# Activation requests shared by two engines, with the opening, the scan loads and the hand-over to retention rearranged

## What was changed

- In `project_first` the first three tiles are normalised ahead of the first weights, and turned into three pairs of PSUM banks (`turned_in`), so that TensorE doesn't wait between them for the banks to be read.
- In `heads_and_recurrence` SyncE requests the high half of an activation tile and ScalarE the low half, after it has evicted the tile before it in that buffer. The next part's weights are requested by ScalarE in eight pieces, one each tile, and no longer by SyncE in one. The recurrent group's rows (`xb`, `gate`) come in four pieces, spread over tiles, and at other tiles than before; the gates' weights too. The load of a k tile for the backward state stands behind that of the activations, one tile nearer to its use.
- Retention's second tile (q, k, v, and its backward state) is loaded in the last part of `heads_and_recurrence`, into a memory `turned_` that is held over three stages and is used for other tiles (`junk`, `zt`, `k_rot`, `q_rot`) before.

```diff
@@ -142,6 +142,10 @@
             for r in range(len(RUNS)):
                 for ct in range(CT):
                     slot(r, ct)
+
+        def turned_in(t, half):
+
+            return ps[2 * t + half if t < 3 else half]
         def taken(eng, e):
@@ -225,7 +229,7 @@
...
-                                 ps[half][:].rearrange("p (k t) -> p k t", k=4)).then_inc(hi, 1)
+                                 turned_in(t, half)[:].rearrange("p (k t) -> p k t", k=4)).then_inc(hi, 1)
                 def take(r, ct):
@@ -247,12 +251,13 @@
                 squares(0)
                 squares(1)
+                squares(2)
                 for k in range(KC):
                     wait(act, w_ld[k % 4], 16 * (k // 4 + 1))
                     act.copy(w_hi[:, k, :], raw[:, k % 4, :]).then_inc(w_hi_ok, 1)
                     if k < 3:
                         high(k)
-                    if k in (1, 3, 5):
+                    if k in (3, 5):
                         squares(2 + k // 2)
                 columns = [(io["conv_w"][k], par[:, :, k]) for k in range(CONV)]
...
@@ -320,12 +325,13 @@
                 dve.wait_ge(g_ld, 16)
                 normed(0)
                 normed(1)
+                normed(2)
                 for k in range(KC):
                     if k < 3:
                         low(k)
                     wait(dve, w_hi_ok, k + 1)
                     dve.tensor_tensor(w_lo[:, k, :], raw[:, k % 4, :], f(w_hi[:, k, :]), ALU.subtract).then_inc(w_lo_ok, 1)
-                    if k in (1, 3, 5):
+                    if k in (3, 5):
                         normed(2 + k // 2)
...
@@ -344,10 +350,11 @@
                 def turn(t):
                     wait(pe, hn, t + 1)
-                    wait(pe, hi, 2 * t)
-                    wait(pe, lo, 2 * t)
+                    if t >= 3:
+                        wait(pe, hi, 2 * t)
+                        wait(pe, lo, 2 * t)
                     for k in range(KC):
-                        last = pe.transpose(ps[k // 4][:, (k % 4) * P:(k % 4 + 1) * P], ht[t % 2][:, k * P:(k + 1) * P], ident[:])
+                        last = pe.transpose(turned_in(t, k // 4)[:, (k % 4) * P:(k % 4 + 1) * P], ht[t % 2][:, k * P:(k + 1) * P], ident[:])
                     last.then_inc(tr, 1)
                 def project(r, ct, k):
...
         y_hi, y_lo = mem.sb("p2_y_hi", [P, TP], F32R), mem.sb("p2_y_lo", [P, TP], F32R)
         m = [f(y_hi[:]), f(y_lo[:])]
         y = i_[1]
-        rope, k_rot, k_tmp = [mem.sb(f"p2_rope{b}", [P, 192]) for b in range(4)], [mem.sb(f"p2_k_rot{b}", [P, HALF]) for b in range(3)], mem.sb("p2_k_tmp", [P, HALF])
+        rope, k_rot, k_tmp = [mem.sb(f"p2_rope{b}", [P, 192]) for b in range(4)], [turned_[:, b * HALF:(b + 1) * HALF] for b in range(3)], mem.sb("p2_k_tmp", [P, HALF])
         vb, state = [vg_a[:, b * HALF:(b + 1) * HALF] for b in range(2)], [state_a] + [mem.sb(f"p2_state{b}", [P, HALF]) for b in range(1, 4)]
-        faded, q_rot = mem.sb("p2_faded", [P, HALF]), [mem.sb(f"p2_q_rot{b}", [P, HALF]) for b in range(3)]
+        faded, q_rot = mem.sb("p2_faded", [P, HALF]), [turned_[:, b * HALF:(b + 1) * HALF] for b in range(3, 6)]
         w, par, lam = channels
@@ -467,22 +474,22 @@
             @block.sync
             def _(sp):
-                def load_t(n):
+                def load_t(n, first=False):
                     b = n % R
                     sp.dma_start(f(t_hi[b][:].rearrange("p k t -> p (k t)")), dr["ht"][tile(n), 0]).then_inc(t_ld[b], 16)
-                    sp.dma_start(f(t_lo[b][:].rearrange("p k t -> p (k t)")), dr["ht"][tile(n), 1]).then_inc(t_ld[b], 16)
-
-                def load_weight(j):
-                    cols = bass.ds(D + COLUMN[j] * HALF, HALF)
-                    sp.dma_start(raw, io["w_in"].rearrange("(k p) c -> p k c", p=P)[:, :, cols]).then_inc(s["w_ld"], 16)
-
-                def load_channels(j):
-                    sp.dma_start(xb[:, PAD:TP], dr["zl"][j][:, PAD:TP] if isinstance(j, int) else dr["zl"][bass.ds(j, 1), :, PAD:TP].rearrange("j p t -> (j p) t")).then_inc(s["x_ld"], 16)
-                    for d in range(2) if j else ():
-                        for x, key in enumerate(("lru_w_r", "lru_w_i")):
-                            for e in range(2):
-                                part_ = slice(64 * e, 64 * e + 64)
-                                sp.dma_start(w[d][x][part_, part_], io[key][d, 2 * j + e]).then_inc(s["wld"], 16)
+                    if first:
+                        sp.dma_start(f(t_lo[b][:].rearrange("p k t -> p (k t)")), dr["ht"][tile(n), 1]).then_inc(t_ld[b], 16)
+
+                def load_row(dst, of, q, ready):
+
+                    part = slice(PAD + q * T // 4, PAD + (q + 1) * T // 4)
+                    sp.dma_start(dst[:, part], dr["zl"][of, :, part]).then_inc(ready, 16)
+
+                def load_gates(j, q):
+                    d, x = q // 2, q % 2
+                    for e in range(2):
+                        part_ = slice(64 * e, 64 * e + 64)
+                        sp.dma_start(w[d][x][part_, part_], io[("lru_w_r", "lru_w_i")[x]][d, 2 * j + e]).then_inc(s["wld"], 16)
                 def store_z(j, n):
@@ -517,6 +524,15 @@
                         sp.dma_start(front[:, 2 * D + HALF:3 * D], io["ret_out_g"].partition_broadcast(P)).then_inc(tb, 16)
                     if n == 7:
                         sp.dma_start(wr[:], io["w_router"].rearrange("(k p) e -> p k e", p=P)).then_inc(tb, 16)
+                    if n == 8:
+                        sp.dma_start(turned_[:, 0:HALF], dr["zq"][0, 1]).then_inc(second_ld, 16)
+                        sp.dma_start(turned_[:, HALF:D], dr["k"][1]).then_inc(second_ld, 16)
+                    if n == 9:
+                        sp.dma_start(turned_[:, D:D + HALF], dr["zq"][2, 1]).then_inc(second_ld, 16)
+                    if n == 10:
+                        for b in range(4):
+                            wait(sp, b_st[b], 16 * len(range(b, NT + 1, 4)))
+                        sp.dma_start(turned_[:, 2 * D:2 * D + HALF], dr["back"][2]).then_inc(second_ld, 16)
                 def load_k(n):
                     b = n % 3
@@ -524,7 +540,7 @@
                         for x in range(3):
                             wait(sp, k_st[x], 16 * len(range(x, NT, 3)))
                     wait(sp, s["bmm"], n - 2)
-                    sp.dma_start(k_rot[b][:], dr["k"][tile(n)]).then_inc(kr_ld[b], 16)
+                    sp.dma_start(k_rot[b], dr["k"][tile(n)]).then_inc(kr_ld[b], 16)
                 def store_state(n):
                     wait(sp, s["up"], n + 1)
@@ -537,7 +553,6 @@
                             wait(sp, s["ev"], NT * j)
                             store_z(earlier, NT - 1)
                             wait(sp, s["y2"], j)
-                        sp.dma_start(gate[:, PAD:TP], dr["zl"][LT + j][:, PAD:TP] if isinstance(j, int) else dr["zl"][bass.ds(LT + j, 1), :, PAD:TP].rearrange("j p t -> (j p) t")).then_inc(s["g_ld"], 16)
                     else:
                         wait(sp, s["ev"], NT * j + n)
                         store_z(j, n - 1)
@@ -546,10 +561,10 @@
                             earlier = at(sp, j - 1)
                             wait(sp, s["ylo"], j)
                             sp.dma_start(dr["yl"][1, earlier], f(y_lo[:])).then_inc(s["st"], 16)
-                        if not last:
-                            following = at(sp, j + 1)
-                            wait(sp, s["w_lo"], KC * j + KC)
-                            load_weight(following)
+                    if 2 <= n < 6:
+                        load_row(gate, LT + j, n - 2, s["g_ld"])
+                    if n >= NT - 4 and not last:
+                        load_row(xb, j + 1, n - NT + 4, s["x_ld"])
                     if j < V_ and NT * j + n + 2 < 2 * NT:
                         load_rope(NT * j + n + 2)
                     if j == Q_ and n in (NT - 2, NT - 1):
@@ -557,17 +572,13 @@
                     if j == V_:
                         if n == 0:
                             sp.dma_start(dr["back"][NT], state[0][:]).then_inc(b_st[0], 16)
-                        if n + 2 < NT:
-                            load_k(n + 2)
                         if n >= 4:
                             store_state(n - 4)
                     if j == G_ and n < 4:
                         store_state(NT - 4 + n)
                     if n == 7 and not last:
-                        following = at(sp, j + 1)
                         wait(sp, s["u4"], j + 1)
                         wait(sp, s["gmm"], NG_ * j + NG_)
-                        load_channels(following)
                     if n == NT - 1:
                         wait(sp, s["yhi"], j + 1)
                         sp.dma_start(dr["yl"][0, j], f(y_hi[:])).then_inc(s["st"], 16)
@@ -577,18 +588,23 @@
                     elif not last:
                         wait(sp, s["pmm"], NT * j + n + 1)
                         load_t(n % R)
-                    if last and 5 <= n < 13:
```

(91 more changed lines are left out.)

## What the kernel has to compute

```python
z = rmsnorm(hs, norm1_g) @ w_in            # 1024 -> 3072 columns: lru_x, lru_gate, q, k, v, g (512 each)
y_lru = rmsnorm((h_fwd + h_bwd) * gelu(lru_gate), lru_out_g)   # conv of 4, then two gated linear scans over t
y_ret = rmsnorm_heads(retention(rotary(q), rotary(k), v)) * out_g * silu(g)   # 4 heads of 128, chunks of 128,
                                           # both directions: intra-chunk scores, a forward and a backward state
hs = hs + concat(y_lru, y_ret) @ w_out
h = rmsnorm(hs, norm2_g)
out = rmsnorm((hs + experts(h))[16:], final_g)   # 16 experts, each takes the 258 tokens with its best affinities
```

## The kernel as it stood

| | |
|---|---|
| time, median of 3 | 2431.76 us (2431.7 to 2432.72) |
| the profiled execution: its time, its span | 2423.31 us, 2421.4 us |
| TensorE busy, 0 to 225 us (first projection) | 200.46 us, granted clock 1.00 |
| TensorE busy, 225 to 745 us (heads and recurrence) | 485.14 us, granted clock 0.95 |
| of that, 500 to 600 us | 86.19 us, granted clock 0.93 |
| TensorE busy, 745 to 1100 us (retention, output, router) | 340.02 us, granted clock 0.96 |
| TensorE busy, 1100 to 1190 us (choice of tokens) | 16.61 us, granted clock 0.50 |
| TensorE busy, 1190 to 2421 us (experts) | 1199.01 us, granted clock 0.99 |
| DMA share, 225 to 745 us | 0.71, 249 GB/s |
| landing of an activation half of 512 KB, median | 4.6 us high, 6.1 us low |

### One profiled run, no edit

The page is one execution under the profiler, slowest core; times in us unless marked ns, Lnnn a source line. Parts: engine busy times, 40 slices in busy tenths (PEclk is TensorE's granted clock), DMA queues, the critical chain, the costliest instruction groups (busy, mean ns, idle before and its releaser), DMA issues.

```text
span 2421.4 us, 39572 instructions
## 1 busy us (share of the span) xinstructions
PE 2241.2 (93%) x15677; PEld 2073.8 (86%) x15677; DVE 1231.8 (51%) x1431; ACT 904.0 (37%) x1067; POOL 953.8 (39%) x945
## 2 busy tenths in 40 slices
PE   5998999998997999992599999999999999999995
PEld 5888677776776888881499999999999999999994
DVE  5321363634344555556455555555555555556564
ACT  4211435342343222222144444444444444445453
POOL 1000696935203444433234432444324444236333
PEclk9999999998998999995699999999999999999998
DMA  7754677766776455534167766676766676668894
GB/s 245 224 163 145 228 246 270 247 245 223 272 257 225 137 177 174 181 126 154 46 195 211 210 197 183 197 205 198 210 178 192 206 209 196 193 187 275 270 297 124
DMA packets 357538, 491.57 MB, mean 203 GB/s; under 512 B 25447, under 2 KB 282557, under 8 KB 355408
## 3 DMA queue, kind: packets, MB, share of 16 engines
q1 hardware_dynamic: 326192, 416.92, 52.9%
q0 software_dynamic: 14736, 49.81, 8.7%
q10 hardware_dynamic: 16528, 23.76, 2.7%
HBM read 388.26 MB, written 102.19 MB: 203 GB/s over the span
## 4 chain that ended last, share of the span: by engine, by line
PE 44%; DMA 2%; issue 2%; POOL 2%; ACT 1%; DVE 1%; ACTq 0%; POOLq 0%
PE p_G L72 7%; PE p_U L72 7%; PE p_G L74 7%; PE p_G L73 7%; PE p_U L73 7%; PE p_U L74 7%; PE p_Y L2027 2%; PE p_X L2017 1%; DMA p_xf<-s_acc 1%; PE p_X L2003 1%; DMA s_acc<-p_ys,p_idx 0%; ACT p_w_hi L1755 0%; DMA out<-p_prow,p_oidx 0%; POOL s_acc L2156 0%; POOL p_prow L2113 0%
## 5 line engine op out<-in xcount | busy, mean ns | idle before, releaser
L1835 DVE TENSOR_TENSOR p_w_lo<-p_raw,p_w_hi 128x2048 fp32r<-128x2048 f32 x189 | 433.6, 2294 | 240.4 <-ACT p_w_hi L1755 240.4
L1755 ACT CAST p_w_hi<-p_raw 128x2048 fp32r<-128x2048 f32 x189 | 360.4, 1907 | 0.0
L72 PE MATMUL p_G<-p_x_hi,p_w_hi 128*128 128x258 f32 x1024 | 292.6, 286 | 1.4 <-DVE p_x_lo L1839 1.4
L72 PE MATMUL p_U<-p_x_hi,p_w_hi 128*128 128x258 f32 x1024 | 291.3, 284 | 0.0
L74 PE MATMUL p_G<-p_x_hi,p_w_lo 128*128 128x258 f32 x1024 | 290.2, 283 | 0.0
L73 PE MATMUL p_G<-p_x_lo,p_w_hi 128*128 128x258 f32 x1024 | 289.9, 283 | 0.0
L2087 POOL TENSOR_SCALAR p_hot<-lane,q_t 86x96 bf16<-86x96 f32 x360 | 288.9, 818 | 0.0
L74 PE MATMUL p_U<-p_x_hi,p_w_lo 128*128 128x258 f32 x1024 | 288.7, 282 | 0.0
L73 PE MATMUL p_U<-p_x_lo,p_w_hi 128*128 128x258 f32 x1024 | 288.6, 282 | 0.0
L2156 POOL DMA_INDIRECT s_acc<-p_ys,p_idx x45 | 76.2, 1694 | 471.0 <-DVE p_ys L1908 461.2
L72 PE MATMUL p_ps<-p_w_hi,p_t_hi 128*128 128x512 f32 x544 | 229.1, 421 | 30.2 <-DMA p_t_lo<-s_ht 22.7
(11 more groups left out here) (316 smaller groups left out, 5309.4 us busy)
## 6 DMA issues: line engine op xcount, KB each, us to landing
p_raw<-in_w_gate SPq DMA_DIRECT2D x64, 1024.0 KB, 5.1
p_raw<-in_w_up SPq DMA_DIRECT2D x64, 1024.0 KB, 5.2
p_raw<-in_w_down SPq DMA_DIRECT2D x64, 1024.0 KB, 6.9
p_t_hi<-s_ht SPq DMA_DIRECT2D x68, 512.0 KB, 4.6
p_t_lo<-s_ht SPq DMA_DIRECT2D x68, 512.0 KB, 6.1
s_ht<-p_t_hi SPq DMA_DIRECT2D x17, 512.0 KB, 6.1
s_ht<-p_t_lo SPq DMA_DIRECT2D x17, 512.0 KB, 6.8
s_zq<-p_zs SPq DMA_DIRECT2D x34, 256.0 KB, 6.5
```

Source lines behind the costliest of these rows:

```text
L72: pe.matmul(out, a_hi, b_hi, start=start, stop=False)
L1755: act.copy(w_hi[i % 3][:], raw[:, i % 4]).then_inc(s["w_hi"], 1)
L1835: dve.tensor_tensor(w_lo[i % 3][:], raw[:, i % 4], f(w_hi[i % 3][:]), ALU.subtract).then_inc(s["w_lo"], 1)
```

## Timing with the edit

Faster: a run takes 1.1% less time than it did.

The changed kernel takes 2402.68 us (median of 4 runs, 2400.74 to 2404.9) against 2431.73 us (4 runs, 2424.38 to 2432.72): a ratio of 0.9887, 95% interval 0.9866 to 0.9909, or 22 to 33 us less. The profiled executions differ by less than the medians, 2421.4 and 2400.1 us of span; runs of the kernel before spread over 2421 to 2433 us in this study, so what follows goes by ratios and by points in the traces.

The account below looks back on a forecast made before the run. Up to 1000 us TensorE was taken as the busy engine, its idle time and half-clock work as what counts; gains of 17 + 3 + 4 + 3 = 27 us, less 2 us, gave 2407 us, range 2396 to 2420.

Parts of the forecast that it names:

- The waits for low halves: TensorE's ten waits for the projections' low halves, up to 1000 us: 17 of 22.7 us counted as removed.
- three remedies: For the low-half waits: k load behind activation load and one tile nearer, low halves to ScalarE, large loads cut; 17 us together.
- The clock: Granted clock 0.93 between 500 and 600 us; fewer idle stretches of TensorE were to win back 3 us.
- the 7 us that the forecast took for lost: Between 500 and 600 us, 14 us at 1.2 GHz were said to lose 7 us.
- The opening: Third low half and first projection can start near 22.5 us: 5 us earlier, 4 kept since weights still have to arrive.
- Retention's second tile: Loading it early removes TensorE's wait of 6.3 us; 3 us counted, as output weights may end the next wait.
- the term for the output weights: At retention's second tile: output weights may end the next wait, so 3 us counted of 6.3.
- ScalarE's issues: ScalarE's hundred more DMA issues were to cost 2 us, taken off the 27 us gain.
- low halves that come late behind ScalarE's long activations: Strongest way to a slower kernel: some 8 us in each of four parts, about 2437 us; chance of slower 0.05.
- The sum: Whole kernel: 17 + 3 + 4 + 3 = 27 us, less 2 us for ScalarE's issues, 25 us gained.

## Review

### Why the prediction was right

**The main cause.** The kernel became 1.1% faster (2402.68 us against 2431.73 us) chiefly because the loads of activation tiles no longer queue in SyncE's program behind the load of a k tile that has to wait. In the third of the four projection parts that k load wanted a scan that TensorE makes one slot later. SyncE stood 91.4 us there, activation requests came in late pairs, and TensorE waited 17.4 us for them between 490 and 650 us. Moving the k load behind the activation load and one tile nearer to its use, and nothing else, took the kernel from 2424.84 to 2408.16 us on one chip, ratio 0.9927 (0.991 to 0.9944), with no wait for activations left there. Adding the rearranged opening gave 0.9891 (0.9875 to 0.9908), as much as the whole change (0.9887, 0.9866 to 0.9909). The moved k load is enough, and it is not the only way: with the k load put back and all else of the change kept, the kernel took 2408.88 us, ratio 0.9928.

**The waits for low halves, 17 of 22.7 us counted as removed.** Right in size and in cause. From the first to the last scan of retention's backward state (147.1 us before, 128.5 after) the profiled time fell by 18.6 us, of which 15.4 us are waits (17.4 to 2.0 us). Ahead of the first scan 5.3 us of such waits went too, but 5.8 us of waits for the weights' low part and 3.0 us for high halves, which the forecast did not have, stand in their place. What the forecast left open is which of its three remedies does it; it named the k load's new place, the requests given to ScalarE and the smaller loads together. They overlap. Alone in the kernel before, the moved k load shortened the scans' stretch by 22.8 us and the requests by ScalarE by 11.1 us. With the opening, the smaller loads and retention's second tile in place, and the k load where it had been, giving the low halves to ScalarE took the stretch from 142.6 to 130.1 us; moving the k load as well left it at 128.5. With all the rest in place, giving them back to SyncE changed the time by less than the runs tell (2401.24 us). So the sharing, which the change is named after, is a second remedy for the same waits: as far as these runs show, it is worth something only where the k load still blocks SyncE. The Trainium skill, "DMA: Bandwidth & Descriptors", section "Issuing engines are not separate DMA queues", says that transfers share the same 16 DMA engines whichever engine started them, and that starting them from several engines saves only the sequencer's time to start them, which it calls usually small. The traces agree that little is to be had once nothing blocks. They differ where SyncE stood waiting: what ScalarE saved then was not the 0.3 to 0.5 us that a start takes but time behind the k load, and by itself that was worth 6.7 us of the kernel's time.

**The clock, counted as 3 us.** Right for the whole change: the stretch of the scans fell by 3.2 us more than its waits did. These are the rows from 500 to 590 us, before and after (us, busy time of TensorE, its weight loads, VectorE, ScalarE and GpSimd, granted clock, DMA share, GB/s):

```profile
500.00:590.00 90.00, 77.23 (x337) 60.32 (x336) 31.47 (x17) 36.46 (x36) 39.39 (x18) 0.92 0.60 204
```

```profile
500.00:590.00 90.00, 90.00 (x442) 72.77 (x441) 40.69 (x24) 42.75 (x42) 50.76 (x25) 1.00 0.85 285
```

With the k load alone moved, the stretch fell by 7.8 us more than its waits, all of the 7 us that the forecast took for lost. The whole change lost part of this again a little later, without an idle stretch. TensorE was busy from 494 to 592 us; the last it did was 34 matmuls of one column each, from 587.8 to 592.0 us, and then its matmuls of 512 columns started 0.43 us apart until 597.7 us (granted clock 0.50 from 592 to 596 us). From 592 to 600 us it was 0.63 and from 600 to 610 us 0.83. With the k load alone moved, the same 34 matmuls were followed by 1.00 in both stretches. What decides between the two is not shown. By these rows the half clock cost the whole change some 4 us there (an estimate: half of 8.0 us busy times 0.74, and of 7.9 us times 0.34), which is the difference between its 128.5 us of scans and the 124.3 us with the k load alone moved.

One wait shows what the clock costs: after 7.15 us idle TensorE started matmuls of 512 columns 0.43 us apart for 5.7 us, and 0.23 us apart from then on; 13 matmuls at 0.2 us more each make 2.6 us lost beside the wait. The Trainium skill, "TensorE: Matmul & The Clock Gate", Part 1, has two clocks of 2.4 and 1.2 GHz set by how busy the engine has lately been; the two spacings agree with these.

**The opening, counted as 4 of 5 us.** Three tiles are normalised and turned ahead of the first weights. Right: the first projection starts at 22.74 instead of 27.43 us, and the 4.7 us are still there 200 us later, since TensorE is busy without a gap for most of the first projection. The weights, for which the forecast kept one of the 5 us back, took none of it.

**Retention's second tile, loaded one stage early and counted as 3 us.** This step missed. The wait of 6.3 us for its loads is gone and its transposes start at 733.1 instead of 762.2 us, a lead of 29.1 us. But the next step of TensorE's program is the transpose of the first tile's output `p_y`, and its lead is 23.5 us, against 22.6 before the stage: 0.9 us. A new wait of 7.9 us stands there instead of one of 1.3 us. Its chain in the kernel after, from the timeline:

```profile
732.84 3.88 ACT L1285 CAST w_out_hi<-p_raw 128x1024 fp32r<-128x1024 f32 x4 [5.49 <-DMA p_raw<-in_w_out]
...
733.92 4.63 DVE L1410 TENSOR_TENSOR w_out_lo<-p_raw,w_out_hi 128x1024 fp32r<-128x1024 f32 x4 [2.81 <-ACT w_out_hi L1285]
...
736.63 0.58 ACT L1256 ACTIVATE p_osq<-p_ps 128x512 f32<-128x512 f32 x1
...
738.47 0.68 DVE L1368 TENSOR_REDUCE p_ss<-p_osq 128x4 f32<-128x512 f32 x1
...
742.03 1.12 PE L1118 MATMUL p_ps<-ident,p_y 128*128 128x128 f32 x4 [7.91 <-DVE p_y L1377]
```

The squares of the first tile stand in ScalarE's program behind four casts of output weights, and these wait for the weights' own 2 MB; their sum then waits until VectorE is through with its four subtractions. In the kernel before the casts start at 756.35 us and the sum at 761.97, both 23.5 us later: this chain sets the lead. The tile that comes early only waits at the next gate. The kernel before with the k load moved and the opening rearranged, where the second tile is still late, is as fast as the whole change, which agrees with it. The forecast had halved the term for the output weights, the right suspect; it should have followed the chain of `p_y` to ScalarE's and VectorE's programs.

**ScalarE's issues, counted as 2 us lost.** Missed as well: no such cost is seen; giving the low halves back to SyncE left the time at 2401.24 us. The forecast also feared low halves that come late behind ScalarE's long activations. They don't: in the scans' stretch ScalarE's requests go out in step with SyncE's (555.43 and 555.41 us), and between 500 and 590 us TensorE is busy for all 90 us.

**The sum.** 25 us were forecast; the medians differ by 29, the interval of the ratio means 22 to 33 us, and the two profiled executions differ by 21.3. That the sum comes so near owes something to luck: the second tile gave 0.9 us and not 3, ScalarE's issues cost nothing and not 2, and the two misses cancel.

### What to carry to other kernels

Where TensorE waits for loads with bandwidth to spare (0.66 of the DMA engines' time between 540 and 590 us here), look at the issuing engine's own waits: a transfer that waits for a consumer's progress should not stand ahead of those that the same consumer needs first. Here it was moved behind them and one step nearer to its use, a change of four lines (which of the two moves did it was not taken apart). Remedies for one wait don't add up (22.8 and 11.1 us alone, 18.6 together with the rest), so try the cheapest alone before a second queue. An early load is worth the distance to the next gate, not the wait that it removes.

### What was not expected of the hardware

At the change from one part to the next VectorE takes the low part of eight weight blocks, 128x512 each. The same instruction takes 0.68 us or 1.77 us. Kernel after, VectorE's rows of three such stretches, at 224, 344 and 602 us (min/median/max ns):

```profile
L845 DVE TENSOR_TENSOR p_w_lo<-front,p_w_hi x8: 681/682/692, 223.9 to 228.1; 128x512 fp32r<-128x512 f32 x8
```

```profile
L845 DVE TENSOR_TENSOR p_w_lo<-front,p_w_hi x8: 879/1766/1791, 344.5 to 355.5; 128x512 fp32r<-128x512 f32 x8
```

```profile
L845 DVE TENSOR_TENSOR p_w_lo<-front,p_w_hi x8: 678/679/1528, 602.1 to 608.0; 128x512 fp32r<-128x512 f32 x8
```

At 344 us GpSimd is working on the rotary products (28.57 of 31 us busy from 337 to 368 us), at 602 us it is mostly idle (7.05 of 28 us from 592 to 620 us). There two of the eight blocks took 1.53 us, those that start at 602.7 and 604.1 us, and just beside them GpSimd ran its only two instructions of these microseconds (602.25 to 603.67 and 603.64 to 605.12 us); the other six took 0.68 us. Eight such blocks take 12.8 us instead of 4.9 to 6.6, where TensorE needs 6.35 us for a tile. Of the ten new waits for `p_w_lo` 2.9 us lie at each of the two changes of part with GpSimd busy, and 2.0 us at the third, so the slow blocks cost TensorE about 1 us at each change. The Trainium skill, "SBUF — State Buffer", section "SBUF: two separate sides", says that VectorE operations with two SBUF inputs and GpSimd operations that read SBUF exclude each other for the whole instruction; the rows agree with it, but no run here took GpSimd's work away to show it.
